# Two pair jobs of two experts each, in plain fp32, among the expert jobs of a decoder trunk

### What is the reference?

```python
D_MODEL = 1024; SEQ = 256; N_EXPERTS = 8; TOP_K = 2; D_FF_EXPERT = 3584

def swiglu(h, wg, wu, wd):
    return (jax.nn.silu(h @ wg) * (h @ wu)) @ wd

def moe_swiglu(h, router_w, wg, wu, wd):
    logits = jnp.einsum('bsd,de->bse', h, router_w, preferred_element_type=jnp.float32)
    top_val, top_idx = lax.top_k(logits, TOP_K)
    gates = jax.nn.softmax(top_val, axis=-1)
    gate = jnp.einsum('bske,bsk->bse', jax.nn.one_hot(top_idx, N_EXPERTS, dtype=jnp.float32), gates).astype(h.dtype)
    out = jnp.zeros_like(h)
    for e in range(N_EXPERTS):
        out = out + gate[..., e:e + 1] * swiglu(h, wg[e], wu[e], wd[e])
    return out
```

### What does the change do?

Job 0 stays. After it come two pair jobs, unrolled, and then the loop. The seven other experts are ranked by their counts; the four smallest form the pairs (ranks 0 and 1, ranks 2 and 3), and the other three run as single jobs in the loop. In a pair job each expert has 64 of the 128 token columns; a pair step uses two weight tiles, one of each expert, straight from the ring in plain fp32, and writes the two halves of the PSUM partitions in turns. An expert of a pair with more than 64 tokens gets a further single job for the rest. Each pair tile is loaded in two halves, and its slots are freed at the end of the step that used them. The rows of a job are added to `row_sums` by two scatters, one per half. The diff, cut to its core:

```diff
 JOB_UNITS = JOB_TILES * TILE // UNIT
-JOBS_MAX = NE + 3
+
+PAIRS = 2
+HALF = P // 2
+PAIR_TILES = 2 * JOB_TILES
+SINGLES = NE - 1 - 2 * PAIRS
+JOBS_MIN = NE - PAIRS
+JOBS_MAX = 10
 JCOLS = JOBS_MAX + 1
+MAPPED = 8
+META = MAPPED + 2 * PAIRS + 2
...
+        def pair_steps_before(j):
+
+            return (j - 1) * JOB_TILES
+
+        def pair_first_halves(j, v):
+
+            g = pair_steps_before(j) + v
+            return pair_half_loaded[g % 4], 32 * (g // 4 + 1)
+
 
 
...
                     if static_first and i < RING:
                         sp.wait_ge(lo_ready, tile_last[T_MOE - RING + i] + 1)
                     else:
+                        if not static_first and i < RING:
+                            sp.wait_ge(pair_step_used, pair_steps_before(PAIRS) + (PAIR_TILES - RING + i) // 2 + 1)
                         sp.wait_ge(lo_ready, j * JOB_UNITS + (U_MOE + (i - RING + 1) * (TILE // UNIT)))
-                    if kind == "d":
-                        src = moe_w_down[0, e, s * SLAB:(s + 1) * SLAB, :]
-                        dst = raw[:, i % RING, :].rearrange("p (k f) -> p k f", k=4)
-                    else:
-                        w = moe_w_gate if kind == "g" else moe_w_up
-                        src = w[0, e, :, s * SLAB:(s + 1) * SLAB]
-                        dst = raw[:, i % RING, :].rearrange("p (k f) -> p k f", k=KD)
-                    if len(src.shape) == 3:
-                        src = src.rearrange("o (k p) f -> p (o k) f", p=P)
-                    else:
-                        src = src.rearrange("(k p) f -> p k f", p=P)
+                    dst, src = expert_tile(e, kind, s, i % RING)
                     sp.dma_start(dst, src).then_inc(slot_loaded[i % RING], 16)
+
+            def expert_tile(e, kind, s, slot):
+
+                if kind == "d":
+                    src = moe_w_down[0, e, s * SLAB:(s + 1) * SLAB, :]
+                    dst = raw[:, slot, :].rearrange("p (k f) -> p k f", k=4)
+                else:
+                    w = moe_w_gate if kind == "g" else moe_w_up
+                    src = w[0, e, :, s * SLAB:(s + 1) * SLAB]
+                    dst = raw[:, slot, :].rearrange("p (k f) -> p k f", k=KD)
+                if len(src.shape) == 3:
+                    return dst, src.rearrange("o (k p) f -> p (o k) f", p=P)
+                return dst, src.rearrange("(k p) f -> p k f", p=P)
+
+            def pair_loads(experts, j):
+
+                for v, (kind, s) in enumerate(job_steps):
+                    for t in (2 * v, 2 * v + 1):
+                        if t >= RING:
+                            sp.wait_ge(pair_step_used, pair_steps_before(j) + (t - RING) // 2 + 1)
+                        elif j > 1:
+                            sp.wait_ge(pair_step_used, pair_steps_before(j - 1) + (PAIR_TILES - RING + t) // 2 + 1)
+                        else:
+                            sp.wait_ge(lo_ready, U_MOE + (JOB_TILES - RING + t + 1) * (TILE // UNIT))
+                    views = [expert_tile(bass.ds(experts[n], 1), kind, s, (2 * v + n) % RING) for n in range(2)]
+                    for half in range(2):
+                        for n in range(2):
+                            slot = (2 * v + n) % RING
+                            dst, src = views[n]
+                            k = dst.shape[1] // 2
+                            ks = slice(half * k, half * k + k)
+                            sp.dma_start(dst[:, ks, :], src[:, ks, :]).then_inc(
+                                (pair_first_halves(j, v)[0], slot_loaded[slot])[half], 16)
 
             def store_rows():
 
...
-            with sp.Fori(1, NE - 1) as j:
-                job_loads(bass.ds(j, 1), j, False)
             sp.wait_ge(meta_ready, 1)
-            jobs = sp.value_load(meta[0:1, 0:1], min_val=NE, max_val=JOBS_MAX)
-            with sp.Fori(NE - 1, jobs) as j:
-                e = sp.value_load(meta[0:1, bass.ds(j - (NE - 2), 1)], min_val=0, max_val=NE - 1)
-                job_loads(bass.ds(e, 1), j, False)
-
-
-            sp.wait_ge(lo_ready, jobs * JOB_UNITS + (U_MOE - JOB_UNITS + (2 * RING + 1) * (TILE // UNIT)))
+            for q in range(PAIRS):
+                both = [sp.value_load(meta[0:1, 1 + MAPPED + 2 * q + n:2 + MAPPED + 2 * q + n], min_val=0, max_val=NE - 1)
+                        for n in range(2)]
+                pair_loads(both, 1 + q)
+            later = sp.value_load(meta[0:1, META - 1:META], min_val=SINGLES, max_val=JOBS_MAX - 1 - PAIRS)
+            with sp.Fori(0, later) as m:
+                e = sp.value_load(meta[0:1, bass.ds(m + 1, 1)], min_val=0, max_val=NE - 1)
+                job_loads(bass.ds(e, 1), m + 1, False)
+
+
+            sp.wait_ge(lo_ready, later * JOB_UNITS + (U_MOE + (2 * RING + 1) * (TILE // UNIT)))
             sp.dma_start(raw[0:1, 0, 0:P], const_f32[0:1, 0:P]).then_inc(slot_loaded[0], 16)
 
...
-            def add_rows():
+            def add_rows(n):
 
                 pool.indirect_dma_start(
-                    out=sums[:, :], out_offset=bass.IndirectOffsetOnAxis(ap=home_row[:, 0:1], axis=0),
+                    out=sums[:, :], out_offset=bass.IndirectOffsetOnAxis(ap=home_row[:, n:n + 1], axis=0),
                     in_=y[:, :], in_offset=None, bounds_check=SEQ + P - 1, oob_is_err=True,
                     compute_op=ALU.add).then_inc(rows_summed, 16)
...
+                add_rows(0)
+                added_half = pool.snap(pool.to_reg(32 * j - 16))
+                pool.wait_ge(zeroed, 1)
+                pool.wait_ge(rows_summed, added_half)
+                add_rows(1)
                 pool.tensor_copy(rt[:, T_GSLOT:T_GSLOT + 1], rt[:, bass.ds(j + T_SGATE, 1)]).then_inc(gate_row_ready, 1)
-                added = pool.snap(pool.to_reg(16 * j))
...
+            def transpose_h(j, i, single):
 
                 slabs = [n for n in (i, i + 1) if n < SLABS]
                 pe.wait_ge(h_ready, SLABS * j + (slabs[-1] + 1))
                 if i >= 2:
-                    pe.wait_ge(hT_lo, TURNS * j + i // 2)
+                    if single is None:
+                        pe.wait_ge(pair_hT_act, TURNS * (j - 1) + i // 2)
+                        pe.wait_ge(pair_hT_dve, (TURNS - 1) * (j - 1) + i // 2)
+                    else:
+                        pe.wait_ge(hT_lo, TURNS * single + i // 2)
                 for n in slabs:
                     for c in range(4):
...
             stay_busy(2)
             first_gather(1)
 
-            def job(j, m):
+            def pair(j):
+
+                for v, (kind, i) in enumerate(job_steps):
+                    if v == 0:
+                        pe.wait_ge(xg_hi_ready, 2 * j + 2)
+                    if kind == "g" and i >= 2:
+                        pe.wait_ge(silu_ready, SLABS * j + (i - 1))
+                    if kind == "u" and i >= 2:
+                        pe.wait_ge(h_ready, SLABS * j + (i - 1))
+                    if kind == "d" and i == 0:
+                        pe.wait_ge(y_act, j)
+                    if kind == "d":
+                        pe.wait_ge(pair_hT_act, TURNS * (j - 1) + i // 2 + 1)
+                        if i < SLABS - 1:
+                            pe.wait_ge(pair_hT_dve, (TURNS - 1) * (j - 1) + i // 2 + 1)
+                    tiles_ = (2 * v, 2 * v + 1)
+                    for q in range(4):
+                        if q == 0:
+                            pe.wait_ge(*pair_first_halves(j, v))
+                        if q == 2:
+                            for t in tiles_:
+                                pe.wait_ge(slot_loaded[t % RING], pair_loads_of(j, t))
+                        for r in range(2):
+                            k = 2 * q + r
+                            for n, t in enumerate(tiles_):
+                                rows = slice(n * HALF, n * HALF + HALF)
+                                weights = raw[:, t % RING, k * 512:k * 512 + 512]
+                                if kind == "d":
+                                    mm = pe.matmul(ps[rows, 6 + r, :], mh_full[:, i % 2, q, rows], weights,
+                                                   start=i == 0 and q == 0, stop=i == SLABS - 1 and q == 3)
+                                else:
+                                    b = (0 if kind == "g" else 2) + i % 2
+                                    mm = pe.matmul(ps[rows, b, :], xg_full[:, k, rows], weights,
+                                                   start=k == 0, stop=k == KD - 1)
+                        if q == 3:
+                            mm.then_inc(pair_step_used, 1)
+                        if kind == "d" and i == SLABS - 2 and q == 0:
+                            transpose_h(j, SLABS - 1, None)
+                    if kind == "g" and i in (2, 4, 6):
+                        transpose_h(j, i - 2, None)
+
+            def job(j, m, s):
 
...
+            job(0, None, 0)
+            for j in range(1, 1 + PAIRS):
+                pair(j)
             pe.wait_ge(meta_ready, 1)
```

(167 more changed lines are left out.)

100 lines of the change are left out of this document (63 added, 37 removed).

### What does the profiler show before the change?

The page is one execution under the profiler, slowest core; times in us unless marked ns, Lnnn a source line. Parts: engine busy times, 40 slices in busy tenths (PEclk is TensorE's granted clock), DMA queues, the critical chain, the costliest instruction groups (busy, mean ns, idle before and its releaser), DMA issues.

```text
span 1357.2 us, 19879 instructions
## 1 busy us (share of the span) xinstructions
PE 1347.2 (99%) x6881; PEld 1137.3 (84%) x6881; DVE 1177.0 (87%) x1368; ACT 1022.2 (75%) x1194; POOL 116.1 (9%) x127
## 2 busy tenths in 40 slices
PE   9999999999999999999999999999999999999998
PEld 8888999988888888888888888888888888888886
DVE  6876655568859999999999999999999999999998
ACT  6666444466758888888888888888888888888886
POOL 1010000000410221100200200020020002003000
PEclk9999999999999999999999999999999999999999
DMA  9943543834758999999999999999999999999980
GB/s 344 369 183 129 186 155 125 279 95 147 253 220 311 377 390 363 391 397 371 373 394 397 350 392 400 372 370 395 394 350 393 399 370 371 395 374 371 394 329 31
DMA packets 184624, 430.90 MB, mean 317 GB/s; under 512 B 6076, under 2 KB 14032, under 8 KB 184576
## 3 DMA queue, kind: packets, MB, share of 16 engines
q1 hardware_dynamic: 181136, 422.81, 83.5%
q0 software_dynamic: 3440, 7.44, 2.6%
HBM read 425.68 MB, written 7.36 MB: 319 GB/s over the span
## 4 chain that ended last, share of the span: by engine, by line
PE 97%; DVE 1%; ACT 1%; DMA 0%; issue 0%; SPq 0%; DVEq 0%; ACTq 0%
PE psum L818 25%; PE psum L813 25%; PE psum L814 25%; PE psum L807 5%; PE psum L809 5%; PE psum L808 5%; PE psum L1428 2%; DMA x_residual<-in_x 0%; PE psum L848 0%; PE psum L1010 0%; PE psum L996 0%; PE psum L1287 0%; PE psum L1120 0%; PE psum L890 0%; PE psum L887 0%
## 5 line engine op out<-in xcount | busy, mean ns | idle before, releaser
L444 DVE TENSOR_TENSOR w_lo<-raw_ring,w_hi 128x1024 fp32r<-128x1024 f32 x674 | 806.9, 1223 | 47.6 <-ACT w_hi L439 11.9
L439 ACT ACTIVATE w_hi<-raw_ring 128x1024 fp32r<-128x1024 f32 x675 | 714.4, 1063 | 161.3 <-PE psum L818 160.7
L813 PE MATMUL psum<-w_hi,xg_hi 128*128 128x512 f32 x896 | 351.1, 392 | 0.1
L814 PE MATMUL psum<-w_hi,xg_lo 128*128 128x512 f32 x896 | 348.8, 389 | 0.0
L818 PE MATMUL psum<-w_lo,xg_hi 128*128 128x512 f32 x896 | 276.0, 389 | 0.0
L426 DVE TENSOR_TENSOR w_lo<-raw_ring,w_hi 128x1024 fp32r<-128x1024 f32 x124 | 151.7, 1231 | 70.6 <-ACT w_hi L418 69.7
L418 ACT ACTIVATE w_hi<-raw_ring 128x1024 fp32r<-128x1024 f32 x124 | 130.7, 1060 | 90.6 <-PE psum L809 66.8
L818 PEld LDWEIGHTS psum<-w_lo,xg_hi 128*128 128x128 f32 x896 | 168.2, 188 | 35.4
L813 PEld LDWEIGHTS psum<-w_hi,xg_hi 128*128 128x128 f32 x896 | 168.2, 188 | 34.4 <-issue 0.3
L814 PEld LDWEIGHTS psum<-w_hi,xg_lo 128*128 128x128 f32 x896 | 168.3, 188 | 34.1
L813 PE MATMUL psum<-w_hi,moe_hT_hi 128*128 128x512 f32 x448 | 175.1, 391 | 0.0
(11 more groups left out here) (318 smaller groups left out, 1432.7 us busy)
## 6 DMA issues: line engine op xcount, KB each, us to landing
raw_ring<-in_moe_w_gate SPq DMA_DIRECT2D x56, 2048.0 KB, 10.4
raw_ring<-in_moe_w_up SPq DMA_DIRECT2D x56, 2048.0 KB, 10.7
raw_ring<-in_moe_w_down SPq DMA_DIRECT2D x56, 2048.0 KB, 10.6
raw_ring<-in_ffn_w_gate SPq DMA_DIRECT2D x5, 2048.0 KB, 11.1
raw_ring<-in_ffn_w_up SPq DMA_DIRECT2D x5, 2048.0 KB, 11.1
raw_ring<-in_ffn_w_down SPq DMA_DIRECT2D x5, 2048.0 KB, 10.5
raw_ring<-in_w_in_ab SPq DMA_DIRECT2D x4, 2048.0 KB, 15.9
raw_ring<-in_w_in_cd SPq DMA_DIRECT2D x4, 2048.0 KB, 9.3
```

Of the source, the lines that this page charges most:

```text
L439: act.activation(wh[:, v % SPLITS, :], moe_raw(i, q), ACT.Copy).then_inc(hi_ready, 1)
L444: dve.tensor_tensor(wl[:, v % SPLITS, :], moe_raw(i, q), wh[:, v % SPLITS, :].bitcast(F32), ALU.subtract).then_inc(lo_ready, 1)
L813: pe.matmul(out_, sh, mh_, start=start, stop=False)
L814: return pe.matmul(out_, sl, mh_, start=False, stop=False)
```

### How long did it take before?

| | before |
|---|---|
| median of 3 runs | 1359.29 us (1359.13 to 1359.95) |
| the profiled execution's own time | 1359.01 us |
| its span in the profile | 1357.2 us |
| TensorE matmul (PE) busy | 1347.2 us, 99% |
| VectorE (DVE) busy | 1177.0 us, 87% |
| ScalarE (ACT) busy | 1022.2 us, 75% |
| hardware DMA queue | 422.81 MB, 83.5% of 16 engines' time |
| chain that ended last | PE 97%, VectorE 1%, ScalarE 1% |

### What was predicted before the run?

The prediction took transfers to replace TensorE as the bound in the pair jobs: 448 us against 469.2 us for four old jobs, so 1359 - 21 = 1338 us, plus 4 us for single jobs, 1342 us, range 1325 to 1375 us.

### What happened to the run time?

The kernel needs nearly the same time, 0.17% more.

The changed kernel takes 1361.64 us (median of 19 runs) against 1359.29 us: ratio 1.0017, 95% interval 1.0010 to 1.0024. It is 2.35 us slower, a small loss that is clear of the measurement's noise. One of the 19 executions took 4168.81 us; it stays out of the ratio, and nothing here explains it. The profiled execution took 1363.64 us, with a span of 1361.9 us.

The account below looks back on a forecast made before the run.

Parts of the forecast that it names:

- All stages outside the pair jobs keep their times: Code outside the pair jobs: the three looped jobs stay at 117.3 us each; no change forecast ahead of the pairs.
- The pair jobs are bound by the transfers, at an estimated 388 GB/s: Pair jobs: 42 tiles, 88.1 MB each, take 227 us, 5.4 us a tile, so transfers replace TensorE as the bound.
- 448 us for the pair stage with the restart of the splits: Two pair jobs: 80 tiles at 5.4 us, 432 us, plus 7 last step, 6 split restart, 3 dips; four old jobs 469.2.
- The 4 us more that were allowed for single jobs without a full ring: Single jobs that no longer have a full ring of loaded tiles ahead: 4 us added, from 1338 to 1342 us.
- At most 180 us of products in a pair job: TensorE in a pair job: 168 pairs of fp32 products, at most 1.07 us each, against 234.6 us for two old jobs.
- The longer routing arithmetic lies off the path: Routing arithmetic, lengthened by the change: claimed to lie off the path, with no time added for it.
- The rival, a paired expert with more than 64 tokens: Expert loop: the rest needs an extra job of 117.3 us, kernel about 1459 us; chance of slower overall 0.28.
- The clock in the gaps: Pair jobs: smaller danger that the granted clock, 1.00 before, falls in gaps left by waiting for loads; no size given.

### Why was the prediction right in the pair jobs and wrong in the total?

The forecast was 1342 us, 17 us faster; measured are 1361.64 us against 1359.29 us before, slightly slower. The main cause is the place of the activation tiles in SBUF: with them moved back to their old addresses and nothing else changed, the kernel took 1340.60 us, and with all tiles back 1340.84 us, 20.8 us less than the changed kernel. The kernel before, with nothing but its job table enlarged by 8 words and so the same 32-byte shift, took 1394.05 us, 34.9 us more. The rest of the change gains 18.3 us, and the shift, which came with 8 more words in a table of indices, takes 20.8 us back.

Point by point:

- **All stages outside the pair jobs keep their times: this is the step that failed.** The forecast left the three looped jobs at 117.3 us each and carried over, unsaid, the time up to the pair jobs. The looped jobs took 123.7 us, 120.6 us and, the last, 3.3 us more than before; the time up to the pair jobs went from 527.8 to 545.0 us. Each fp32r product of 512 columns had gone from 0.2270 to 0.2335 us, since its activation tile lay 32 bytes higher. With the tiles back, 8.7 us vanish behind the pair jobs and 13.8 us ahead of them. Of the 13.8 us some 2.6 us belong to that one profiled execution, which began with a wait for its input and a lower clock; with the tiles 64 bytes up the end of job 0 came 11.7 us later than with the tiles back. The kernel showed the enlarged table, a constant named `PHASE` ahead of the activation tiles, and the order of the allocations; the rows showed no price for them, and the forecast had no term for the layout at all.
- **The pair jobs are bound by the transfers, at an estimated 388 GB/s: right.** The hardware queue moved 147.62 MB in 380 us of the pair jobs, 388 GB/s, at a busy share of 102.5%, while TensorE was busy for 162 of 219 us in one stretch of them and 155 of 220 us in the other. The same stage took 444.7 us with slow fp32r products and 444.6 us with fast ones. With the second half of each pair tile cut to 16 of 128 partitions the two jobs took 363.0 us.
- **448 us for the pair stage with the restart of the splits, against 469.2 us: right.** Measured, with the tiles back, are 444.6 us and 3.8 us more in the first single job behind them, together 448.4 us, against 469.9 us. The 4 us more that were allowed for single jobs without a full ring were not needed: the second single job took 117.5 us, its old time.
- **At most 180 us of products in a pair job: right, as a bound.** The measured half step below takes 3.65 us; 42 of them are 153 us.
- **The longer routing arithmetic lies off the path: wrong, by about 3 us.** With the tiles back, job 0 still ended at 531.1 us instead of 527.8. Of this lag 2.8 us arise while the routing is worked out, where TensorE's weight loads waited 2.8 us and its products 1.3 us for `w_lo` of VectorE, which did not occur before; no run tests that cause by itself. The 3.4 us and the allowance of 4 us that was not needed nearly cancel, so it is in part luck that 1340.84 us without the shift comes so close to the forecast's 1342 us.
- **The rival, a paired expert with more than 64 tokens: did not occur.** The changed kernel issued 28 loads of whole gate tiles, 7 slabs for each of 4 single jobs, which are job 0 and three in the loop.
- **The clock in the gaps: it fell, and the next loads were late all the same.** Early in the second pair job TensorE waited 4.01 us for a load; the granted clock of the stretch from 765 to 775 us was 0.69, part of it at the lower level of 1.2 GHz, and a half step took 6.59 us instead of 3.65. Behind it TensorE still waited 1.25 us for the next load.

Timeline of TensorE in the changed kernel, inside the pair jobs (16 records, two a product, are one half step of 8 products; in brackets the idle time ahead and what ended it):

```profile
656.67 3.65 PE L1534 MATMUL psum<-raw_ring,xg_full 128*64 128x512 f32 x16 [1.77 <-DMA raw_ring<-in_moe_w_up]
661.79 3.65 PE L1530 MATMUL psum<-raw_ring,moe_hT_full 128*64 128x512 f32 x16 [1.47 <-DMA raw_ring<-in_moe_w_down]
...
769.64 6.59 PE L1534 MATMUL psum<-raw_ring,xg_full 128*64 128x512 f32 x16 [4.01 <-DMA raw_ring<-in_moe_w_up]
```

Most half steps are preceded by a wait of about 1.5 us for a load: this is where TensorE's gain went. Four pairs of products in 3.65 us are 0.91 us a pair, against the 0.267 us for pairs of 128 columns from which the bound was scaled.

What isn't settled is why this place of the activation tiles is fast and the ones 32 and 64 bytes above it are not.

### What carries over to other kernels?

Growing any small tile moves all tiles behind it, and the moved tiles can have a price of their own. So before a change is judged by its total, compare the time of one unchanged product in both traces, at the same granted clock; if 20 of the same products in a row take 3% longer, as here, look at the addresses first, give the grown tile room that moves nothing else, and time the change again. Faster products gain only down to the time of the transfers: here two experts' weights, 88.1 MB at the measured 388 GB/s, need 227 us whatever the engine does, against 235 us for two single jobs. So the pair stage became about 5% shorter, though TensorE was busy for only 319 us of it instead of 470 us.

### What did the runs show of the hardware?

- The speed of an fp32r product depends on where its activation operand lies: 0.2270 us at one place, 0.2335 us with it 32 or 64 bytes higher, at a granted clock of 1.00 in both. The plain fp32 products of the pair jobs, whose activation tile `xg_full` moved as well, don't show it: eight took 3.65 us with the tiles 32 bytes up and with the tiles back. The Trainium skill, SBUF — State Buffer, Operand start alignment, says that a 4-byte operand may start at any multiple of 4 bytes and that this concerns legality, not speed. All three places are legal by it; the traces add that they don't run alike.
- Plain fp32 products on the two column halves in turns overlap: eight products of 512 columns took 3.65 us. One alone, with a single row and 512 columns at a clock of 1.00, was recorded as two instructions busy for 1.12 us together, the next starting after 1.05 us; four in sequence with 128 columns took 0.79 us up to the next instruction. By the first, eight in sequence would take some 8 us, by the second, scaled to 512 columns, some 6 us; both are estimates. The Trainium skill, TensorEngine Tiling (Array Packing), Key Properties, says that tiles work independently and can run matmuls in parallel; the trace agrees, with 3.65 us for eight.
- Sustained loads of one core, nearly all of 1 MB, reached 388 GB/s over 380 us.
- Loads of 16 of 128 partitions are dear for their bytes: with every second load so cut, the queue moved 271 GB/s at a share of 97%, against 388 GB/s with whole ones.
